# First attention: the causal mask is added to the scores by VectorE, and the maxima of both components are taken in one instruction

## The edit

The 64 mask products (eight in each head) are no longer issued. The products of blocks 3, 2 and 0 follow one another, and the last product of each component signals `scores_done`. VectorE adds the mask to the diagonal square of each block in the accumulators, for blocks 3, 2 and 0 both components in one instruction of 128x256, for block 1 in two of 128x128. Each addition signals the new semaphore `score_masked`, for which VectorE waits before the maximum. The maxima of blocks 3, 2 and 0 take both components in one instruction, those of block 1 stay two. Everything behind the negation is as before. The second attention keeps its own mask products.

```diff
+    mask_two = mask_r.bitcast(F32).rearrange("p (a t) -> p a t", a=1).to_broadcast([P, 2, P])
...
-                    pe.matmul(ps[:, bank, off:off + (b + 1) * P], q[rows, self.Q_, b * P:(b + 1) * P],
-                              k[rows, self.K_, 0:(b + 1) * P], start=q is bh and k is bh, stop=False,
-                              skip_group_check=True)
-
-        def score_masks(self, pe, h, blocks):
-            for c, b in blocks:
-                bank, off = score_place(h, c, b)
-                pe.matmul(ps[:, bank, off + b * P:off + (b + 1) * P], ident_r, mask_r, start=False, stop=True,
-                          skip_group_check=True).then_inc(s.scores_done, 1)
+                    end = pe.matmul(ps[:, bank, off:off + (b + 1) * P], q[rows, self.Q_, b * P:(b + 1) * P],
+                                    k[rows, self.K_, 0:(b + 1) * P], start=q is bh and k is bh, stop=q is bl,
+                                    skip_group_check=True)
+                    if q is bl:
+                        end.then_inc(s.scores_done, 1)
 
         def scores(self, pe, h):
             pe.wait_ge(s.qk_lo, 2 * h + 2)
-            for b in (3, 2):
+            for b in (3, 2, 0):
                 self.score_products(pe, h, b)
-            self.score_masks(pe, h, ((0, 3), (1, 3), (0, 2), (1, 2)))
-            self.score_products(pe, h, 0)
             if h > 0:
                 pe.wait_ge(s.o_norm, h)
             if 0 < h < HEADS - 1:
                 self.score_products(pe, h, 1)
-                self.score_masks(pe, h, ((0, 0), (1, 0), (0, 1), (1, 1)))
             else:
-                self.score_masks(pe, h, ((0, 0), (1, 0)))
                 for c in range(2):
                     if c:
                         pe.wait_ge(s.scores_done, 8 * h + 7)
                     self.score_products(pe, h, 1, (c,))
-                    self.score_masks(pe, h, ((c, 1),))
+
+        def score_pair(self, h, b):
+
+            if b == 1:
+                for c in range(2):
+                    bank, off = score_place(h, c, b)
+                    yield c, 1, ps[:, bank, off:off + 2 * P].rearrange("p (a t) -> p a t", a=1)
+                return
+            bank, off = score_place(h, 0, b)
+            yield 0, 2, ps[:, bank:bank + 2, off:off + (b + 1) * P]
...
         def softmax(self, dve, h):
             for n, b in enumerate(ORDER):
-                for c in range(2):
-                    bank, off = score_place(h, c, b)
-                    dve.wait_ge(s.scores_done, 8 * h + SCORED[b][c])
-                    dve.reduce_max(mx[:, 2 * n + c:2 * n + c + 1], ps[:, bank, off:off + (b + 1) * P],
-                                   axis=AX_X).then_inc(s.max_done, 1)
-                dve.wait_ge(s.max_done, 8 * h + 2 * n + 2)
+                dve.wait_ge(s.scores_done, 8 * h + SCORED[b][1])
+                for c, count, both in self.score_pair(h, b):
+                    square = both[:, :, b * P:(b + 1) * P]
+                    dve.tensor_tensor(square, square, mask_two[:, 0:count, :], ALU.add).then_inc(s.score_masked, 1)
+                for c, count, both in self.score_pair(h, b):
+                    dve.wait_ge(s.score_masked, 5 * h + n + c + 1)
+                    dve.reduce_max(mx[:, 2 * n + c:2 * n + c + count], both, axis=AX_X).then_inc(s.max_done, 1)
+                dve.wait_ge(s.max_done, 5 * h + n + (2 if b == 1 else 1))
```

More of the change, by code:

```diff
@@ L251, in program @@
         max_done = new("max_done")
+        score_masked = new("score_masked")
         negmax = new("negmax")
```

## The computation

```python
def diff_attention(x, w_qkv, w_o, ..., lambda_init):
    # q, k: 8 heads x 2 components x 64; v: 8 heads x 128
    q = apply_partial_rope(q, cos, sin) * (HEAD_DIM ** -0.5)
    k = apply_partial_rope(k, cos, sin)
    ...
    def block(args):                       # 4 blocks of 128 query rows
        s = jnp.einsum('bqhcd,bkhd->bhcqk', ...)        # scores, both components
        s = jnp.where(key_pos <= q_pos, s, -jnp.inf)    # causal mask
        p = jax.nn.softmax(s, axis=-1)
        a = p[:, :, 0] - lam * p[:, :, 1]
        return jnp.einsum('bhqk,bkhe->bqhe', a, v)
    ...
    o = rmsnorm(o, subln_g) * (1.0 - lambda_init)
    return o.reshape(B, S, V_WIDTH) @ w_o
```

## Baseline

| | before |
|---|---|
| median of 3 runs | 2600.95 us (2598.19 to 2611.74) |
| the profiled execution's own time | 2600.92 us |
| its span, first to last instruction | 2599.1 us |
| mean granted TensorE clock | 0.988 |
| PE busy | 2536.1 us, 98%, 12830 matmuls |
| DVE busy | 1355.2 us, 52% |
| ACT busy | 1085.2 us, 42% |
| POOL busy | 1219.7 us, 47% |
| the first attention | about 10% of the span, up to 250 us |

### Profiler output for the unedited kernel

One profiled execution on the slowest core, in us unless ns is written; L12 is line 12 of the kernel. 1 busy time (PEld: TensorE's weight loads), 2 busy tenths in 40 slices (PEclk: granted clock), 3 DMA queues, 4 the chain that ended last, 5 costly groups with the idle time before them and its releaser, 6 DMA issues.

```text
span 2599.1 us, 31870 instructions
## 1 busy us (share of the span) xinstructions
PE 2536.1 (98%) x12830; PEld 2129.7 (82%) x12830; DVE 1355.2 (52%) x2094; ACT 1085.2 (42%) x1853; POOL 1219.7 (47%) x698
## 2 busy tenths in 40 slices
PE   7999999999999999999999999999999999999997
PEld 6888988888889888887777777888888888888886
DVE  6776550533544604417765675661653775652654
ACT  5554541334324412324554463532433653542432
POOL 3333664355455744445455454535446425544443
PEclk9999999999999999999999999899999999999998
DMA  5222333332333333334444343223323122323322
GB/s 159 60 73 59 90 97 97 96 96 77 106 98 83 104 98 97 97 84 117 126 134 126 118 145 91 74 79 116 97 84 96 38 59 71 90 82 113 97 85 69
DMA packets 440660, 245.42 MB, mean 94 GB/s; under 512 B 15392, under 2 KB 434336, under 8 KB 440512
## 3 DMA queue, kind: packets, MB, share of 16 engines
q1 hardware_dynamic: 440512, 243.37, 32.4%
HBM read 240.03 MB, written 2.26 MB: 93 GB/s over the span
## 4 chain that ended last, share of the span: by engine, by line
PE 89%; DVE 6%; ACT 2%; POOL 1%; DMA 1%; issue 1%; SPq 0%; DVEq 0%; POOLq 0%; ACTq 0%
PE ps L524 28%; PE ps L526 28%; PE ps L525 28%; PE ps L2653 1%; PE ps L1510 1%; DVE tmp L2911 1%; PE ps L1427 0%; DVE acc L1489 0%; POOL wl L498 0%; DVE acc L1483 0%; PE ps L1533 0%; DMA xT<-in_xT 0%; ACT wh L490 0%; ACT tmp L1670 0%; POOL sm L1827 0%
## 5 line engine op out<-in xcount | busy, mean ns | idle before, releaser
L498 POOL TENSOR_TENSOR wl<-stg,wh 128x1024 fp32r<-128x1024 f32 (+4 forms) x447 | 1004.8, 2255 | 1115.2 <-ACT wh L490 1105.9
L524 PE MATMUL ps<-hh,wh 128*128 128x512 f32 (+2 forms) x2292 | 861.6, 376 | 23.6 <-DVE hl L1075 9.7
L525 PE MATMUL ps<-hl,wh 128*128 128x512 f32 (+2 forms) x2292 | 850.9, 371 | 0.0
L526 PE MATMUL ps<-hh,wl 128*128 128x512 f32 (+2 forms) x2292 | 850.6, 371 | 0.0
L490 ACT ACTIVATE wh<-stg 128x1024 fp32r<-128x1024 f32 (+4 forms) x447 | 436.1, 985 | 314.1 <-DMA stg<-in_mlp_w_down 109.0
L524 PEld LDWEIGHTS ps<-hh,wh 128*128 128x128 f32 (+1 forms) x2292 | 434.4, 190 | 103.3 <-issue 20.0
L526 PEld LDWEIGHTS ps<-hh,wl 128*128 128x128 f32 (+1 forms) x2292 | 434.0, 189 | 74.7
L524 PE MATMUL ps<-bh,wh 128*128 128x512 f32 (+1 forms) x1320 | 492.9, 373 | 2.2 <-DVE acc L820 0.6
L525 PEld LDWEIGHTS ps<-hl,wh 128*128 128x128 f32 (+1 forms) x2292 | 434.6, 190 | 71.9 <-issue 1.0
L525 PE MATMUL ps<-bl,wh 128*128 128x512 f32 (+1 forms) x1320 | 489.3, 371 | 0.0
L526 PE MATMUL ps<-bh,wl 128*128 128x512 f32 (+1 forms) x1320 | 489.3, 371 | 0.0
(11 more groups left out here) (316 smaller groups left out, 2614.5 us busy)
## 6 DMA issues: line engine op xcount, KB each, us to landing
stg<-in_ffn_up SPq DMA_DIRECT2D x88, 512.0 KB, 3.8
stg<-in_mlp_w_up SPq DMA_DIRECT2D x64, 512.0 KB, 4.1
stg<-in_mlp_w_down SPq DMA_DIRECT2D x64, 512.0 KB, 3.9
stg<-in_ssd_in_proj SPq DMA_DIRECT2D x48, 512.0 KB, 3.9
stg<-in_attn_w_qkv SPq DMA_DIRECT2D x24, 512.0 KB, 4.0
stg<-in_conv_w_in SPq DMA_DIRECT2D x24, 512.0 KB, 3.8
stg<-in_ffn_down SPq DMA_DIRECT2D x32, 384.0 KB, 3.5
bg<-running SPq DMA_DIRECT2D x16, 640.0 KB, 5.2
```

Of the source, the lines that this page charges most:

```text
L498: pool.tensor_tensor(wl[:, slab.slot, w], stg[:, slab.slot, w], wh[:, slab.slot, w].bitcast(F32), ALU.subtract).then_inc(s.lo_done, 1)
L524: pe.matmul(po, lh, rh, start=start, stop=False)
L525: pe.matmul(po, lh, rl, start=False, stop=False)
L526: return pe.matmul(po, ll, rh, start=False, stop=stop)
```

## Forecast, written ahead of the run

TensorE's chain bounds the kernel, but in middle heads it waits for VectorE and ScalarE. Middle heads 7.1, head 0 0.8 + 1.0, head 7 -0.3, clock 0.5: +9.1 on 2600.92, forecast 2610.0 us, range 2603 to 2618.

## Timing with the edit

Run time went up by 0.55%.

The changed kernel has a median of 2616.95 us (2615.28 to 2621.98, 9 runs), the kernel before 2600.95 us (2598.08 to 2611.74, 9 runs beside them). The ratio is 1.0055 with a 95% interval of 1.0046 to 1.0064: 16 us slower. The forecast was 2610.0 us in a range of 2603 to 2618. The measured time lies in that range, 1 us from its upper end, and above the 2606 to 2614 that the forecast gave to its own sum. The profiled execution has a span of 2614.4 us, 15.3 more than before.

The account below looks back on a forecast made before the run.

Parts of the forecast that it names:

- The bound of the middle heads: Heads 1 to 6: small engines decide when the K projection starts, so removing mask products from TensorE gains nothing.
- The masks put on VectorE: Middle heads: additions of 0.45 us each, less 0.16 for merged maxima, delay the third negation 1.19 us; 7.1 in all.
- Clock in the middle heads: Two or three middle heads fall to low clock in the Q projection, 0.1 to 0.3 us each, 0.5 in all.
- Head 0: First head: VectorE delay of 0.78 us counts as +0.8, and low clock after TensorE's idling adds 1.0.
- Rival (a): Middle heads: GpSimd's subtraction catches VectorE's last two weighings, +3.3 us over six heads, 2613.3 us; chance 0.14.
- the two rivals: Middle heads: (a) GpSimd catches VectorE's weighings, +3.3 us, chance 0.14; (b) uncovered low clock, up to 9.6 us, chance 0.14.
- Head 7: Last head: TensorE gains 0.5 to 0.7 us, the VectorE combination comes 1.65 later; net -0.3 us.

Follow-up runs that it names:

- e1: Kernel before with the merged maxima alone, masks still TensorE products, no VectorE additions; 2603.91 us, ratio 1.0002.
- e2: Changed kernel without any mask, neither TensorE products nor VectorE additions; 2606.80 us, ratio 1.0020.
- e5: Changed kernel with TensorE's mask products kept too, and GpSimd's first subtraction behind each head's exponentials held until the probabilities are combined; 2608.96 us, ratio 1.0028.
- e10: Changed kernel with GpSimd's output-norm power ahead of its third subtraction, and its first subtraction held in head 0 alone; 2610.66 us, ratio 1.0034.
- e3: Changed kernel with TensorE's mask products kept, so the mask is added twice; 2617.78 us, ratio 1.0062.
- e4: Changed kernel with GpSimd's first subtraction behind each head's exponentials held until VectorE has combined the probabilities; 2611.66 us, ratio 1.0040.
- e8: Changed kernel with GpSimd's power of the output norm put ahead of its third slab subtraction of the head; 2612.85 us, ratio 1.0045.

## Afterwards

### Why the prediction was right, and where it was not

- **The bound of the middle heads: right.** TensorE waits there for a chain of small engines, and the 64 products were worth nothing (e1 and e2 at a clock of 1.00: 25.82 and 25.79 us).
- **The masks put on VectorE: right in size.** The groups by form of the changed kernel give 423 ns for the addition (0.42 taken from the row of 418) and 1224 ns for the merged maximum of 2 x 512 (1.21 worked out):

```profile
L1732 DVE TENSOR_TENSOR ps<-ps,cr 128x256 f32<-128x256 f32 x24 | 10.2, 423 | 0.0
L1735 DVE TENSOR_REDUCE sm<-ps 128x2 f32<-128x1024 f32 x8 | 9.8, 1224 | 0.3
L1735 DVE TENSOR_REDUCE sm<-ps 128x2 f32<-128x768 f32 x8 | 7.7, 958 | 0.3
```

  The step is 1.15 us a head in e5 and 1.22 at the negation in the changed kernel; 1.19 was forecast.
- **Clock in the middle heads: right in place and price, short in number.** It fell in five of six in the profiled execution, not in two or three, each time in the Q projection, and cost 0.2 us each because the wait for the exponentials lay behind it. e2 shows the full price, 1.57 us, where nothing covers it; 1.6 was the row's. The reason given, that the section turns idler without the mask products, is not enough: e10 has none and kept 1.00 in all six heads, e3 has them all and fell in two. What decides it stays open.
- **Head 0: the step that failed.** It said that GpSimd's subtraction moves with ScalarE by 0.78 us and that TensorE, rid of its masks, arrives some 2 us early. It arrived 6.2 us early, for the most part because the low clock that the kernel before has in head 0's score products and K projection (0.50 from 41.48 to 51.72) was not there. The prediction took no account of it, and took its price of a low stretch from head 7. What TensorE finished early was the K projection; ScalarE's copy of it and the next slab's conversion follow the exponentials at once then, and GpSimd has two slabs in a row, from 52.20 to 56.84. The second catches the combination. It cost 2.8 us, and the idle TensorE and its low clock another 2.5 us up to the next head; 1.8 had been summed for both. With the catches taken away and the K projection as early (e10), head 0 is at +1.5, near that sum. Without mask products head 0's clock up to the K projection's end was low for 0 us (the changed kernel, e2, e10) or 6.8 us (e4, e8), with them for 10 us or more in seven profiles of eight; that the change itself shortens this stretch is likely, but with one profile of each kernel it is not shown.
- **Rival (a)** was priced as 0.55 us a head at L1742, and held to fit by 0.2 us. It came in head 1 at the instruction behind it, and through rope and the output norm it cost 1.3 us more in head 2. In the other heads the low clock kept it away; with the clock at 1.00 it came in four heads of e3 and in all six of e10. I had judged the two rivals apart, while the low clock decides whether the catch comes.
- **Head 7: right** (-0.4, forecast -0.3).
- Heads 0 and 2 hold 4.8 of the 5.6 us by which the attention's sum exceeds the forecast. The time fell within the range by 1 us although neither was foreseen; in that the forecast was lucky.

### What to carry to other kernels

Work taken off the busiest engine is worth something only where nothing slower is waited for behind it; in a loop with several such waits, look at the last one before counting. Before counting on when an engine arrives, read the granted clock of that stretch: head 0's K projection took 8.4 us in one kernel and 5.8 in the other with the same products. An engine that finishes early also starts its readers early: follow what the copy, the conversion and the subtraction behind it will now run beside. Where VectorE and GpSimd both work from SBUF, compare their starts to a tenth of a microsecond before and after the edit, for a shift of 0.15 us moved 2.2 us of VectorE's time here.

### What the runs showed of the hardware

- A VectorE instruction with two operands in SBUF (combination, rope) is held by a GpSimd subtraction as fully as a single-source one: 2.52 instead of 0.35 us in head 1 of the changed kernel, 2.78 instead of 0.69. The negation over two columns and the variance over four are held too (1.74 and 1.36 us instead of 0.17), while the additions and maxima on the accumulators never were, also beside a running subtraction (0.42 and 1.22 us in head 0). The Trainium skill ("SBUF — State Buffer", section "SBUF: two separate sides") names, among the VectorE instructions that GpSimd can block, those with two SBUF inputs beside those in a two-port mode. By that rule, the trace agrees.
- A low stretch of the granted clock cost a middle head 1.57 us where nothing covered it (e2, heads 1 and 2: 27.36 us against 25.79), and 0.2 us where VectorE's chain did (27.33 against 27.10 in e5). Without the mask products it came in three middle heads of e2, and that kernel was 2.9 us slower by the medians than e1, which has them. Whether such small products keep the clock up is not settled by this: e10 has none and kept 1.00 in all six heads, and e3 fell in two with them.
- Between a VectorE instruction and one that waits for it there were 0.03 to 0.04 us (131.00 + 0.42, then 131.45, and 131.45 + 1.22, then 132.71, in the changed kernel).
